# Attention order, FFN input in pieces, whole slices at the start and 40 columns of the last norm on POOL

## The chip, the cores and the metric

One Trainium2 chip, one program on its 8 cores. Each core computes the heads and tokens given to it, without traffic between cores while it runs. The time is device microseconds of the slowest core, taken over several runs.

## What is computed

One layer of a decoder, for a prompt of 1024 tokens and 8 decode tokens per sequence of 8. Cut to what matters:

```python
h = rmsnorm(x, mix_pre_norm)
z = h @ w_in                     # q/k/v of 8 differential heads (A), q/k/v of 3 dilated groups (B), 2 gates
qa, ka, qb, kb = rope_partial(...)          # first quarter of every 64-wide component
oa = diff_finish(softmax(q1 k1) v - lam * softmax(q2 k2) v, subln_w)   # causal; decode over a paged cache
ob = combine_groups(dilated window attention of 3 groups)
m  = sigmoid(g_A) * oa + sigmoid(g_B) * (ob @ w_b_up)
x  = x + rmsnorm(m @ w_out, mix_post_norm)
x  = x + rmsnorm((silu(u[:H]) * u[H:]) @ w_down, ffn_post_norm)        # u = rmsnorm(x) @ w_gu, H = 2816
# rmsnorm(x, g) = x * rsqrt(mean(x * x) + 1e-6) * g
```

## The kernel before, in words

**Work of a core.** A core has all tokens for its share of the heads (TOK = 1032 columns: 8 decode tokens, DEC_T, ahead of 1024 prompt tokens) and 136 tokens of its own (OWN) for gates, output product and FFN. Features lie on the partitions, in KT = 8 slices of 128. The input projection is made in high precision from two halves of each operand: `h = h_hi + h_lo`, `w = w_hi + w_lo`, and three products (L755 for the first block, L809 for all others).

**Start.** SP loads gains (L648) and x slice by slice, each slice as 1024 and as 8 columns (L650, L651); behind slices 0 and 2 it asks for halves of the first two weight blocks (L626). ScalarE makes `h_hi` of a slice (L1009) and the high half of weights (L1002), then a square (L1016); VectorE makes `h_lo` (L1177) and the low half of weights (L1164). TensorE's first block takes, for each slice, six parts of three products into six PSUM areas. POOL zeroes buffers and fetches lambda and the page table (L711 to L716).

**Order of the work.** `prompt_schedule()` writes one list of steps, which every engine walks for its own part. The letters of its strings are: P a product of the projection, D a step of decode attention (score, turn, values), S the scores of a unit (a head of the dilated or differential attention: units 0 to 3 are dilated, 4 to 11 differential), C its exponentials on ScalarE and their combination on VectorE, A the turn (transpose) of its probabilities on TensorE, V the product with the values. `finish()` writes the last part with the gates. Two PSUM buffers `p_z` serve the products in turn (product j waits until product j-2 is evacuated), two buffers `p_t` serve the turns. Before certain steps `next_block` puts the split of the next weight block: twice L1002 on ScalarE and twice L1164 on VectorE. Values are evacuated by ScalarE (L1033), queries and keys by VectorE's rotation (L1256 to L1274). The exponentials of a differential unit (L1097, two of 1024 columns) wait for a bias that VectorE makes (L1327, L1331), those of a dilated unit are L1089. The copies of turned keys are L1070 and L1071, those of turned probabilities L1079, the evacuation of decode values L1119. Cosine and sine tables are turned by TensorE (L797, L800) and copied by ScalarE (L1058).

**Norms and FFN** (`merge_and_ffn`). UPS products, then OUTS products (L1585) go to 4 PSUM banks; ScalarE squares and scales each (L1625, L1626); VectorE adds the squares as they come (L1676); TensorE sums over partitions (L1568), with 14 spare products behind it (L1590), whose result nobody reads; ScalarE takes the root (L1619), VectorE the reciprocal (L1659), multiplies and adds in two halves of 4 slices (L1689, L1692) and makes the FFN input `h2` (L1714). GU products (L1596) start on the first half. A full float32 product of them stands as two records in the trace, so a group of 8 slices is 16. The squares of the new x are reduced at L1665. Behind the DOWN products (L1609) comes the last norm, the same operations on VectorE, and the store of y.

Of the kernel before, what the change touches and what calls it, by code (L numbers as in the profile page):

```python
# [60 lines left out]
PART_MAX = 392  # L61
FIRST = NG
# [114 lines left out]
def prompt_schedule():  # L177
# [41 lines left out]
    scored, combined, turned, valued = (iter(range(UNITS)) for _ in range(4))  # L219

    def run(pattern):
# [3 lines left out]
        for letter in pattern:  # L225
# [22 lines left out]
    def finish():  # L248

        steps = next(pieces) + run("DAS") + [("turn_ob", 0, 0)] + run("VD") + [("own_h", 0, 0)] + run("CD")  # L250
# [4 lines left out]
        steps += [("b_max", 0, 0)] + gates(10, 11) + [("d_norm", 0, 0), ("root", 0, 0)] + gates(11, 12)  # L255
        steps += [("b_turn", 0, 0), ("d_pick", 0, 0), ("o_scale", 0, 0)] + gates(12, 13)
        steps += [("b_part", 0, 0)] + gates(13, 14) + [("b_part", 1, 0), ("sigmoid", 0, 0)] + gates(14, 15)
# [4 lines left out]
    def scaled_in_time(steps):  # L262

        out, pending, since = [], None, 0
        for step in steps:
# [10 lines left out]
            if step[0] == "values":  # L276
# [7 lines left out]
    attention = ["PSPPCSA", "PVPCSA", "PVPCSA", "PVPCA", "PVP", "SPCPAPVP", "SPCPAPVP", "SPCPAPVPP", "SPCPAPVPPP", "SPCPAPVPP",  # L284
                 "SPCPAPVP", "SPCPP"]
    steps += run("".join(attention).replace("P", "PD").replace("DC", "CD"))
    steps += finish()
    assert not [*decode, *first, *scored, *combined, *turned, *valued, *pieces]
# [17 lines left out]
def whole(nc, d, sb, ps, sem, keep, s_shift, s_out, s_vout, s_kout, s_y_out):  # L306
# [7 lines left out]
    with ctx:  # L314
# [42 lines left out]
        dot = sb(ctx, "p_lam_dot", [P, 2])  # L357
        table_f, table_in = (aT[:, 3 + j, 0:32] for j in range(2))
# [40 lines left out]
        b_out = scores[0:ROWS_B, 1, 512:512 + BW]  # L399
        first_ps = [z_ps[0][:, :], z_ps[1][:, :]] + [scores[:, c, b:b + 512] for c in range(2) for b in (0, 512)]  # L400
# [6 lines left out]
        s_hi = sem("p_hi")  # L407
        s_sq = sem("p_squared")
# [202 lines left out]
        hid_two, = homes(val[0], FB - 7)  # L611
        keep.update(m=m_home, gate=gate_home, silu=silu_home, rstd=rstd_home, up=up_home, total=total_home,
# [5 lines left out]
        merge = merge_and_ffn(nc, d, sem, keep, s_y_out)  # L618
        block = ctx.enter_context(nc.Block())

        @block.sync
        def _(sp):
            def load(l, ks=slice(0, KT), s_in=None):
                kind, section, b = loads[l]
# [1272 lines left out]
```

## Time and profile before

| what | value |
|---|---|
| runs | 637.8, 639.98, 640.13 us; median 639.98 |
| the profiled execution's own time | 637.63 us |
| its span, first to last instruction (core 1) | 635.9 us |
| spans of the 8 cores | 627.7 to 635.9 us |
| busy: TensorE, VectorE, ScalarE, POOL | 595.2, 286.4, 164.5, 77.0 us |
| bytes moved | 123.12 MB, mean 194 GB/s |
| shares of the chain that ended last | PE 82%, DVE 6%, DMA 4%, SPq 3%, ACT 3% |

PE is TensorE, DVE VectorE, ACT ScalarE, POOL GpSimd, SP SyncE; L809 is line 809 of the kernel. A row of a timeline has the start in us from the span's start, the duration, the engine, line and operation, what it writes and reads, its size, and in brackets how long the engine stood idle before it and what released it. Timings of the trace are those of one core in one execution.

### The profile page before, as it was taken

How to read it: one execution, taken by the hardware profiler on the slowest of the kernel's cores; microseconds unless marked ns; L12 is line 12 of the kernel's file. 1: busy time of each engine (PE TensorE's matmuls, PEld its weight loads, DVE VectorE, ACT ScalarE, POOL GpSimd, SP SyncE). 2: the span in 40 equal slices, each digit the busy share in tenths (PEclk: the TensorE clock that was granted, in tenths of full speed). 3: DMA queues.
4: the chain of work that ended last, by engine and by line, in shares of the span. 5: the costliest groups of instructions: out<-in, count | busy, mean ns of one | idle time of the engine just before them, and what ended most of it. 6: DMA issues, size and time to landing. Idle time of an engine off the chain costs nothing.

```text
span 635.9 us, 11264 instructions; the slowest of 8 cores (627.7 to 635.9 us)
## 1 busy us (share of the span) xinstructions
PE 595.2 (94%) x4498; PEld 535.8 (84%) x4498; DVE 286.4 (45%) x770; ACT 164.5 (26%) x360; POOL 77.0 (12%) x95
## 2 busy tenths in 40 slices
PE   2899999999998899999999899989999899999995
PEld 2899999998777788888887878867779899999994
DVE  1873566586533552556634563461324532222002
ACT  3841131232232132332332231231323220001110
POOL 3002011111211222333211212100000000000000
PEclk9998999999978999999999999999999999999998
DMA  8947868666505347776634234279936588888880
GB/s 170 257 109 204 226 184 226 212 175 209 166 16 192 101 140 232 240 219 166 213 107 142 85 122 134 74 211 327 386 107 202 168 279 284 287 280 284 293 279 36
DMA packets 75940, 123.12 MB, mean 194 GB/s; under 512 B 6872, under 2 KB 53464, under 8 KB 75456
## 3 DMA queue, kind: packets, MB, share of 16 engines
q1 hardware_dynamic: 65984, 82.97, 42.1%
q0 software_dynamic: 9760, 39.16, 19.5%
q8 instruction: 36, 0.59, 0.4%
q10 hardware_dynamic: 144, 0.26, 0.1%
q14 instruction: 16, 0.13, 0.1%
HBM read 119.87 MB, written 7.96 MB: 201 GB/s over the span
## 4 chain that ended last, share of the span: by engine, by line
PE 82%; DVE 6%; DMA 4%; SPq 3%; ACT 3%; issue 1%; DVEq 0%; ACTq 0%
PE p_z L809 34%; PE p_scores L1596 13%; PE p_scores L1609 6%; PE p_z L817 4%; PE p_t L881 3%; DMA ring<-w_own 3%; PE p_z L926 2%; PE p_scores L1585 2%; PE p_scores L866 2%; PE p_z L898 2%; PE p_z L918 2%; PE p_t L872 2%; PE p_scores L857 2%; PE p_scores L755 2%; DMA p_sinT<-xT 1%
## 5 line engine op out<-in xcount | busy, mean ns | idle before, releaser
L809 PE MATMUL p_z<-h_hi,p_whi 128*128 128x384 f32 (+2 forms) x464 | 153.0, 330 | 0.7 <-DVE p_kT L1259 0.3
L809 PE MATMUL p_z<-h_hi,p_wlo 128*128 128x384 f32 (+2 forms) x464 | 147.9, 319 | 0.0
L809 PE MATMUL p_z<-h_lo,p_whi 128*128 128x384 f32 (+2 forms) x464 | 147.9, 319 | 0.0
L809 PEld LDWEIGHTS p_z<-h_hi,p_whi 128*128 128x128 f32 x464 | 88.1, 190 | 10.1 <-issue 7.3
L809 PEld LDWEIGHTS p_z<-h_lo,p_whi 128*128 128x128 f32 x464 | 88.0, 190 | 0.0
L809 PEld LDWEIGHTS p_z<-h_hi,p_wlo 128*128 128x128 f32 x464 | 87.8, 189 | 0.0
L1596 PE MATMUL p_scores<-p_kT,ring 128*128 128x136 f32 x704 | 82.2, 279 | 1.5 <-DVE p_kT L1714 1.5
L1596 PEld LDWEIGHTS p_scores<-p_kT,ring 128*128 128x128 f32 x704 | 81.8, 190 | 1.9 <-DVE p_kT L1714 1.1
L733 POOL DMA_INDIRECT p_pages<-cache_v,p_rows x32 | 33.1, 1034 | 187.3 <-PE p_z L918 182.7
L733 POOL DMA_INDIRECT p_pages<-cache_k,p_rows x32 | 30.8, 964 | 108.1 <-PE p_z L898 88.5
L1002 ACT ACTIVATE p_whi<-p_raw 128x512 fp32r<-128x512 f32 x56 | 32.4, 625 | 32.7 <-PE p_z L809 19.0
L1164 DVE TENSOR_TENSOR p_wlo<-p_raw,p_whi 128x512 fp32r<-128x512 f32 x56 | 36.2, 684 | 8.3 <-ACT p_whi L1002 8.3
L1256 DVE LOAD_MASK_SELECT p_rot<-p_z x46 | 0.6, 14 | 86.6 <-PE p_z L809 62.7
L1033 ACT ACTIVATE p_vT<-p_z 128x384 f32<-128x384 f32 (+2 forms) x26 | 11.8, 452 | 93.9 <-PE p_z L809 93.9
L926 PEld LDWEIGHTS p_z<-h_own,ring 128*128 128x128 f32 x256 | 31.8, 197 | 5.1 <-issue 5.0
L926 PE MATMUL p_z<-h_own,ring 128*128 128x136 f32 x256 | 33.7, 290 | 0.5 <-DMA ring<-w_own 0.5
L1314 DVE TENSOR_TENSOR p_val<-p_t,p_rstd 128x384 f32<-128x384 f32 (+1 forms) x32 | 15.8, 498 | 34.0 <-PE p_t L834 33.9
L817 PE MATMUL p_z<-p_oA,p_raw 128*128 128x136 f32 x224 | 30.3, 290 | 0.2 <-DVE p_kT L1259 0.2
L817 PEld LDWEIGHTS p_z<-p_oA,p_raw 128*128 128x128 f32 x224 | 28.3, 198 | 1.9 <-DVE p_kT L1259 1.1
L1327 DVE CUSTOM_DVE_ANT_0 p_scores<-p_scores,p_mask 128x1024 f32<-128x1024 f32 (+1 forms) x20 | 25.3, 1299 | 10.2 <-PE p_scores L866 5.2
L1609 PE MATMUL p_scores<-p_val,ring 128*128 128x136 f32 x240 | 29.1, 279 | 0.0
L1609 PEld LDWEIGHTS p_scores<-p_val,ring 128*128 128x128 f32 x240 | 28.4, 190 | 0.0
(254 smaller groups left out, 789.2 us busy)
## 6 DMA issues: line engine op xcount, KB each, us to landing
ring<-w_own SPq DMA_DIRECT2D x94, 512.0 KB, 5.0
p_raw<-w_sections SPq DMA_DIRECT2D x40, 512.0 KB, 6.4
old_win_sample<-state_win POOLq DMA_DIRECT2D x8, 512.0 KB, 7.3
b_kT<-win_kT SPq DMA_DIRECT2D x1, 1664.0 KB, 16.2
p_prob<-xT SPq DMA_DIRECT2D x2, 512.0 KB, 7.7
p_raw<-w_sections SPq DMA_DIRECT2D x4, 256.0 KB, 8.9
p_pages<-xT SPq DMA_DIRECT2D x2, 512.0 KB, 7.5
p_raw<-win_v SPq DMA_DIRECT2D x1, 1024.0 KB, 18.5
```

Of the source, the lines that this page charges most:

```text
L733: pool.indirect_dma_start(pages[l % RING_A][:, j, :], None, src[:, :], bass.IndirectOffsetOnAxis(rows[:, g:g + 1], 0)).then_inc(s_page[l % ...
L755: mm = nc.tensor.matmul(z[:, 0:end - start], w[b][:, k, :], h[:, k, start:end], start=(k == 0 and m == 0), stop=(k == KT - 1 and m == 2))
L809: mm = nc.tensor.matmul(z[:, 0:end - start], w[m % 2][:, k, :], h[:, k, start:end], start=(k == 0 and p == 0), stop=(k == KT - 1 and p == 2))
L817: mm = nc.tensor.matmul(z[:, 0:OWN], w[:, k, :], h_q[:, k, :], start=(k == 0), stop=(k == KT - 1))
L881: mm = nc.tensor.matmul(t[:, 0, :], aT[:, b, :], val[buf][:, at, half * P:(half + 1) * P], start=(b == 0), stop=(b == blocks_of(n) - 1))
L926: mm = nc.tensor.matmul(z[:, 0:OWN], ring[n % RING][:, k * P:(k + 1) * P], h_own[:, k, :], start=(k == 0), stop=(k == KT - 1))
L1002: nc.scalar.activation(w_hi[m % 2][:, ks, :], w[:, ks, :], ACT.Copy).then_inc(s_whi, 1)
L1164: nc.vector.tensor_tensor(w_lo[m % 2][:, ks, :], w[:, ks, :], w_hi[m % 2][:, ks, :].bitcast(F32), ALU.subtract).then_inc(s_wlo, 1)
L1314: nc.vector.tensor_tensor(val[buf][:, at:at + w, cols], t[:, 0:w, :], rstd[:, tiles[0]:tiles[0] + w].unsqueeze(2).broadcast_to([P, w, P]), ...
L1327: nc.vector.tensor_tensor_reduce(src, src, mask[:, 0:columns_of(n)], 1.0, NEG, ALU.add, ALU.max, s[:, MAX + c:MAX + c + 1]).then_inc(s_ste ...
L1596: mm = nc.tensor.matmul(out, w[:, k * P:(k + 1) * P], h2[:, k, :], start=(k == 0), stop=(k == KT - 1))
L1609: mm = nc.tensor.matmul(out, w[:, k * P:(k + 1) * P], hid[f], start=(f == 0), stop=(f == FB - 1))
```

## The change

Five things are changed at once.

1. **Begin.** A slice of x comes in one transfer of 1032 columns, the gains behind slice 0, and the first weight halves are asked for from ScalarE's queue. In `x_in` the 8 decode columns now lie last; POOL makes their `h_hi` and `h_lo`, three small operations per slice, and asks for lambda and the page table behind slice 2. The first weight half is split before slice 0, and slice 0 is made in parts of 640 and 384 columns. TensorE begins with 26 products of ones whose result is dropped (COLD).
2. **Tables.** The first query product stands between the second and the third table.
3. **Attention.** E stands for the exponentials alone and comes right behind S (or behind the turns of the unit before, for dilated units), C is the combination alone. A dilated unit's turn waits for the exponential and no longer for the reciprocal. `DA` becomes `AD`: a turn stands before the decode step. In `finish()` the last turn of the dilated output is first, and gate 12 stands before `b_turn`.
4. **FFN input.** Six PSUM banks in place of four (the two `p_t` are added); `h2 = x * g` and `gy = y * g` are made before the norm is known, and `h2 += gy * rstd` in four pieces of two slices; the first four GU groups run slice by slice next to each other; 8 spare products in place of 14; the mean of the new x stands behind four groups.
5. **Last norm.** Columns 0 to 95 on VectorE, 96 to 135 on POOL.

The diff, cut to its core:

```diff
+COLD = 26
     def run(pattern):
...
             elif letter == "C":
-                u = next(combined)
-                steps += [("exp", u, 0), ("combine", u, 0)]
+                steps.append(("combine", next(combined), 0))
+            elif letter == "E":
+                steps.append(("exp", next(raised), 0))
...
-        steps = next(pieces) + run("DAS") + [("turn_ob", 0, 0)] + run("VD") + [("own_h", 0, 0)] + run("CD")
+        steps = next(pieces) + [("turn_ob", 0, 0)] + run("DASEVD") + [("own_h", 0, 0)] + run("CD")
...
-    steps += [("first", 0, 3), ("first", 0, 4), ("first", 0, 5)] + [("table", 0, i) for i in range(TABLES)]
-    steps += run("PPTPPTPPTPPTPTPTP")
+    steps += [("first", 0, 3), ("first", 0, 4), ("first", 0, 5)]
+    query, *late = run("P")
+    steps += run("BB") + [query] + run("BBB") + late + run("PTPPTPPTPPTPTPTP")
...
-    attention = ["PSPPCSA", "PVPCSA", "PVPCSA", "PVPCA", "PVP", "SPCPAPVP", "SPCPAPVP", "SPCPAPVPP", "SPCPAPVPPP", "SPCPAPVPP",
...
-    steps += run("".join(attention).replace("P", "PD").replace("DC", "CD"))
+    attention = ["PSEPPCSAE", "PVPCSAE", "PVPCSAE", "PVPCA", "PVP", "SEPCPAPVP", "SEPCPAPVP", "SEPCPAPVPP", "SEPCPAPVPPP",
...
+    steps += run("".join(attention).replace("P", "PD").replace("DC", "CD").replace("DA", "AD"))
...
-                sp.dma_start(x_in[k][:, DEC_T:TOK], d["xT"][:, k, 0:SEQ]).then_inc(s_x[k], 16)
-                sp.dma_start(x_in[k][:, 0:DEC_T], d["xT"][:, k, SEQ:TOK]).then_inc(s_x[k], 16)
+                sp.dma_start(x_in[k], d["xT"][:, k, :]).then_inc(s_x[k], 16)
...
+            for k in range(KT):
+                pool.wait_ge(s_x[k], 16)
+                new = x_in[k][:, SEQ:TOK]
+                nc.gpsimd.tensor_scalar(h_hi[:, k, 0:DEC_T], new, gain[:, k:k + 1], None, ALU.mult).then_inc(s_hi_new, 1)
...
+                nc.gpsimd.tensor_scalar(new_x[k % 2], new, gain[:, k:k + 1], None, ALU.mult).then_inc(s_hi_new, 1)
...
+                nc.gpsimd.tensor_tensor(h_lo[:, k, 0:DEC_T], new_x[k % 2], h_hi[:, k, 0:DEC_T].bitcast(F32),
...
+            for _ in range(COLD):
+                nc.tensor.matmul(t_ps[0][:, 0, :], keep["ones"][:, :], keep["ones"][:, :], start=True, stop=True)
...
                 elif kind == "turn_a":
-                    pe.wait_ge(s_a, n + 1)
+                    if n < BH:
+                        pe.wait_ge(s_p, 2 * n + 2)
+                    else:
+                        pe.wait_ge(s_a, n + 1)
...
+            load(act, 0, HALVES_K[0])
+            load(act, 1, HALVES_K[0])
...
+            split(0, 0)
...
+                for at, end in ((0, FIRST_SEQ), (FIRST_SEQ, SEQ)) if k == 0 else ((0, SEQ),):
...
-    BANKS = 4
+    BANKS = 6
...
-        for k in range(2 * KT - 2):
+        for k in range(KT):
...
+        for k in range(KT):
+            if k % PIECE == 0:
+                pe.wait_ge(s_h2, k // PIECE + 1)
+            for out, w in zip(outs, ws):
+                mm = nc.tensor.matmul(out, w[:, k * P:(k + 1) * P], h2[:, k, :], start=(k == 0), stop=(k == KT - 1))
...
+        mean_of(1)
...
+        for j in range(KT // PIECE):
...
+            nc.vector.tensor_tensor(gy[:, ks, :], gy[:, ks, :], rstd[0].unsqueeze(1).broadcast_to([P, PIECE, OWN]),
+                                    ALU.mult).then_inc(s_hr, 1)
...
+            nc.vector.tensor_tensor(h2[:, ks, :], h2[:, ks, :], gy[:, ks, :], ALU.add).then_inc(s_h2, 1)
...
+        for cols in (BY_POOL, BY_DVE):
+            nc.vector.reciprocal(rstd[2][:, cols], rstd[2][:, cols]).then_inc(s_rstd, 1)
...
+        add_part(nc.vector, dve, BY_DVE, s_n, norms, s_x1)
...
+    def gpsimd(pool):
...
+        add_part(nc.gpsimd, pool, BY_POOL, s_np, 0, s_xp)
```

**How the order moves, 1.** ScalarE in unit 5 (differential). `p_dval` is the evacuation of a decode step's values, `p_whi` the weight split, `p_vT` that of a value product, `p_prob` the exponentials. Before:

```order
L1119 ACTIVATE p_dval<-p_z 128x256
L1002 ACTIVATE p_whi<-p_raw 128x512 x2
L1033 ACTIVATE p_vT<-p_z 128x264
L1097 ACTIVATE p_prob,p_st<-p_scores,p_st 128x1024 x2
L1107 ACTIVATE p_dst<-p_dmax,p_dst 128x1
L1113 ACTIVATE p_dprob,p_dst<-p_z,p_dst 128x256
```

And in the changed kernel:

```order
L1161 ACTIVATE p_dval<-p_z 128x256
L1139 ACTIVATE p_prob,p_st<-p_scores,p_st 128x1024 x2
L1037 ACTIVATE p_whi<-p_raw 128x512 x2
L1075 ACTIVATE p_vT<-p_z 128x264
L1149 ACTIVATE p_dst<-p_dmax,p_dst 128x1
L1155 ACTIVATE p_dprob,p_dst<-p_z,p_dst 128x256
```

The exponentials moved ahead of the weight split and of the value product's evacuation. Unit 7 has the same rows; in unit 8 they moved ahead of the split alone, in unit 10 ahead of an evacuation alone.

**How the order moves, 2.** ScalarE at the start. Before:

```order
L1005 ACTIVATE p_rstd_own<-eps 128x1
L1009 ACTIVATE h_hi<-p_prob,norm_gains 128x1032
L1002 ACTIVATE p_whi<-p_raw 128x512 x2
L1016 ACTIVATE p_val<-p_prob 128x1032
L1009 ACTIVATE h_hi<-p_prob,norm_gains 128x1032
L1016 ACTIVATE p_kT<-p_prob 128x1032
```

And in the changed kernel:

```order
L636 DMA p_raw<-w_sections 128x4x128 x2
L1042 ACT_TABLE_LOAD
L1042 ACTIVATE p_rstd_own<-eps 128x1
L1037 ACTIVATE p_whi<-p_raw 128x512
L1048 ACTIVATE h_hi<-p_prob,norm_gains 128x640
L1048 ACTIVATE h_hi<-p_prob,norm_gains 128x384
L1037 ACTIVATE p_whi<-p_raw 128x512
L1058 ACTIVATE p_val<-p_prob 128x1032
```

The first split moved ahead of slice 0, whose first part has 640 columns, and the transfers of the first weights are issued here.

## Rows read from the trace of the kernel before

**Rows 1.** Part 1 of the page, busy time of each engine.

```profile
PE 595.2 (94%) x4498; PEld 535.8 (84%) x4498; DVE 286.4 (45%) x770; ACT 164.5 (26%) x360; POOL 77.0 (12%) x95
```

**Rows 2.** The list of cores, the slowest one.

```profile
core 1: 635.9 us, clock 0.982
```

**Rows 3.** Windows, core 1: busy PE, PEld, DVE, ACT, POOL; clock; DMA share; GB/s.

```profile
170.00:180.00 10.00, 8.19 (x36) 6.15 (x35) 2.73 (x8) 1.94 (x4) 0.00 (x0) 0.83 0.30 108
...
210.00:220.00 10.00, 8.40 (x69) 7.28 (x68) 3.93 (x10) 2.90 (x6) 2.56 (x3) 1.00 0.41 124
```

**Rows 4.** Timeline of the start, ScalarE and TensorE: first block.

```profile
8.02 1.16 ACT L1009 ACTIVATE h_hi<-p_prob,norm_gains 128x1032 fp32r<-128x1032 f32 x1 [5.76 <-DMA p_prob<-xT]
...
11.34 0.56 PE L755 MATMUL p_z<-h_hi,p_whi 128*128 128x264 f32 x1 [11.34 <-DVE p_wlo L1164]
...
25.05 0.39 PE L755 MATMUL p_z<-h_hi,p_whi 128*128 128x264 f32 x1 [1.32 <-DVE h_lo L1177]
...
39.10 0.34 PE L755 MATMUL p_scores<-h_hi,p_wlo 128*128 128x384 f32 x1
```

**Rows 5.** DMA issues: transfers, size of each, median us to landing.

```profile
p_prob<-xT SPq DMA_DIRECT2D x2, 512.0 KB, 7.7
...
p_prob<-xT SPq DMA_DIRECT2D x2, 4.0 KB, 8.9
```

**Rows 6.** Timeline of TensorE, the tables.

```profile
48.30 0.66 PE L797 MATMUL p_t<-ident,p_pages 128*128 128x128 f32 x4 [1.25 <-ACT p_cosT L1058]
```

**Rows 7.** Timeline of TensorE, attention, three waits.

```profile
175.84 0.69 PE L857 MATMUL p_scores<-p_kT,p_qT 64*128 64x512 f32 x1 [1.81 <-ACT p_prob L1089]
...
215.72 0.63 PE L872 MATMUL p_t<-ident,p_prob 128*128 128x128 f32 x4 [1.35 <-DVE p_st L1339]
...
356.07 0.66 PE L872 MATMUL p_t<-ident,p_prob 128*128 128x128 f32 x4 [1.55 <-DVE p_dpT L1384]
```

**Rows 8.** Timeline of ScalarE, VectorE and TensorE, unit 5.

```profile
254.54 1.14 ACT L1002 ACTIVATE p_whi<-p_raw 128x512 fp32r<-128x512 f32 x2
...
258.67 0.17 DVE L1331 TENSOR_SCALAR p_st<-p_st 128x2 f32<-128x2 f32 x1
...
259.25 0.39 ACT L1033 ACTIVATE p_vT<-p_z 128x264 f32<-128x264 f32 x1 [3.57 <-PE p_z L809]
...
261.62 0.21 ACT L1097 ACTIVATION_READ_ACCUMULATOR p_prob<-p_scores,p_st 128x1 f32 x1
...
260.47 0.44 PE L809 MATMUL p_z<-h_hi,p_whi 128*128 128x384 f32 x1
```

**Rows 9.** Timeline of VectorE and TensorE, unit 8.

```profile
346.90 0.17 DVE L1331 TENSOR_SCALAR p_st<-p_st 128x2 f32<-128x2 f32 x1
...
346.98 1.29 DVE L1164 TENSOR_TENSOR p_wlo<-p_raw,p_whi 128x512 fp32r<-128x512 f32 x2
...
349.09 0.44 PE L809 MATMUL p_z<-h_hi,p_whi 128*128 128x384 f32 x1 [0.32 <-DVE p_kT L1259]
```

**Rows 10.** Timeline of VectorE and TensorE, unit 10.

```profile
402.87 0.17 DVE L1331 TENSOR_SCALAR p_st<-p_st 128x2 f32<-128x2 f32 x1
...
404.68 0.44 PE L809 MATMUL p_z<-h_hi,p_whi 128*128 128x384 f32 x1
```

**Rows 11.** Timeline of TensorE, gates and window scores.

```profile
438.71 0.59 PE L941 MATMUL p_z<-b_kT,qsB 128*32 128x512 f32 x1 [0.64 <-DMA b_kT<-win_kT]
```

**Rows 12.** Timeline of VectorE and TensorE, norm before the FFN.

```profile
500.07 1.00 DVE L1659 RECIPROCAL p_pages<-p_pages 128x136 f32<-128x136 f32 x1 [1.00 <-ACT p_pages L1619]
...
505.47 2.13 DVE L1665 TENSOR_REDUCE p_pages<-p_val 128x136 f32<-128x1088 f32 x1
...
505.56 0.61 PE L1596 MATMUL p_scores<-p_kT,ring 128*128 128x136 f32 x3 [0.90 <-DVE p_kT L1714]
```

**Rows 13.** Timeline of VectorE at the end; the groups by form, POOL.

```profile
632.30 0.73 DVE L1692 TENSOR_TENSOR x_own<-x_own,p_kT 128x544 f32<-128x544 f32 x1
...
L724 POOL MEMSET p_pages<- 128x1152 f32 x1 | 1.1, 1065 | 27.6 <-DVE h_lo L1177 27.6
```

More of the change, by code:

```diff
@@ L218, in prompt_schedule @@
     first = iter([("turn_s", b, j) for b in range(2) for j in range(len(A_PARTS))])
-    scored, combined, turned, valued = (iter(range(UNITS)) for _ in range(4))
+    scored, raised, combined, turned, valued = (iter(range(UNITS)) for _ in range(5))
+    tables = iter(range(TABLES))
     def run(pattern):
@@ L234, in run @@
             elif letter == "C":
-                u = next(combined)
-                steps += [("exp", u, 0), ("combine", u, 0)]
+                steps.append(("combine", next(combined), 0))
+            elif letter == "E":
+                steps.append(("exp", next(raised), 0))
+            elif letter == "B":
+                steps.append(("table", 0, next(tables)))
             elif letter == "A":
@@ L357, in whole @@
         dot = sb(ctx, "p_lam_dot", [P, 2])
+        new_x = [sb(ctx, f"p_newx{u}", [P, DEC_T])[:, :] for u in range(2)]
         table_f, table_in = (aT[:, 3 + j, 0:32] for j in range(2))
@@ L619, in whole, with load @@
         block = ctx.enter_context(nc.Block())
+        def load(engine, l, ks=slice(0, KT), s_in=None):
+            kind, section, b = loads[l]
+            n = 3 * section + ("query", "keys", "vals").index(kind)
+            engine.dma_start(raw[l % RAWS][:, ks, :], d["w_sections"][n, :, ks, b * P:(b + 1) * P])\
+                .then_inc(s_in or s_w[l % RAWS], 16)
         @block.sync
         def _(sp):
-            def load(l, ks=slice(0, KT), s_in=None):
-                kind, section, b = loads[l]
-                n = 3 * section + ("query", "keys", "vals").index(kind)
-                sp.dma_start(raw[l % RAWS][:, ks, :], d["w_sections"][n, :, ks, b * P:(b + 1) * P])\
-                  .then_inc(s_in or s_w[l % RAWS], 16)
             def store_own(kind, section):
@@ L1527, in merge_and_ffn @@
     HALVES = (slice(0, KT // 2), slice(KT // 2, KT))
+    BY_DVE, BY_POOL = slice(0, 96), slice(96, OWN)
+    PIECE, TOGETHER = 2, 4
     def product(g):
@@ L1573, in tensor @@
         for j in range(UPS):
+            if j == 4:
+                pe.wait_ge(*keep["oa_turned"])
             out, w = group(j), weights()
@@ L1588, in tensor @@
         mean_of(0)
-        for k in range(2 * KT - 2):
+        for k in range(KT):
             nc.tensor.matmul(keep["spare"][:, 0:OWN], keep["ones"][:, :], m[:, k % KT, :], start=True, stop=True)
-        for g in range(GUS):
+        outs, ws = [], []
+        for g in range(TOGETHER):
+            outs.append(group(G_GU + g))
+            ws.append(weights())
+            unit += 1
+        for k in range(KT):
[3 more added lines that the diff above has]
+                mm = nc.tensor.matmul(out, w[:, k * P:(k + 1) * P], h2[:, k, :], start=(k == 0), stop=(k == KT - 1))
+                if k == KT - 1:
+                    mm.then_inc(s_y, 1)
+        mean_of(1)
+        for g in range(TOGETHER, GUS):
             out, w = group(G_GU + g), weights()
             for k in range(KT):
-                if g == 0 and k % (KT // 2) == 0:
-                    pe.wait_ge(s_h2, 2 * k // KT + 1)
                 mm = nc.tensor.matmul(out, w[:, k * P:(k + 1) * P], h2[:, k, :], start=(k == 0), stop=(k == KT - 1))
@@ L1598, in tensor @@
             unit += 1
-            if g == 1:
-                mean_of(1)
         for j in range(DOWNS):
```

139 lines of the change are left out of this document (96 added, 43 removed).

## The prediction

> **What bounds the kernel now.** I read the totals first. TensorE is busy for 595.2 us of 635.9 [rows 1], so two things can shorten the program: the 41 us in which it has no work, and the stretches in which its work runs at a lower clock. The list of cores shows the second: core 1, the slowest, has a mean granted clock of 0.982 [rows 2]. In the view of 10 us windows the one from 170 to 180 has 0.83 [rows 3]: at 1.2 GHz in place of 2.4 all through it would have 0.50, so it holds 3.4 us of half clock, in which 1.7 us of work are lost. Core 1 has five windows like it, the next one among them; the window from 210 to 220 has 1.00 [rows 3].
>
> Then I read TensorE's timeline for each stretch that the edits touch, and beside it the engine that ends the wait: the start [rows 4], the tables [rows 6], three waits of the attention for an exponential, its sum or a turned decode probability [rows 7], and the norms behind the two output products [rows 11, 12].
>
> **Begin.** Slice 0 of x reaches ScalarE at 8.02, its first product starts at 11.34 and the last one of this stage at 39.10 [rows 4], which ends about 39.3: 28 us. The five slices from 25.05 on take 14.2 us, 2.84 each, so eight at this pace are 22.7 us. What the stage loses is half clock at its start and waits, such as the 1.32 us before 25.05 [rows 4]. Now three things come earlier. A slice counted as landed with its 4 KB piece, which took 8.9 us where the 512 KB piece took 7.7 [rows 5]; one transfer saves about 1.2 us. The first weight halves are split while the slice is awaited, so that between slice and first product each of the two engines has 640 columns, and no longer 1032 (1.16 us on ScalarE, rows 4) and a split. I take 9.5 for the first product; 8.3 is the end if all of it is saved, 11.3 if nothing is. The 26 dropped products run before it and let the clock rise beforehand. 9.5 and 22.7 make 32.2; with the wait of 1.3 for a slice and 0.3 for the small pieces the stage ends at 33.8. **Gain 5.5** (3.4 if the start stays at 11.3 and only the clock is gained; 7.5 if no slice is waited for). The pieces made on POOL are 8 columns each. Their only bound here is its memset of 1152 columns, 1.06 us [rows 13]; even three such per slice stay near the slice's own 2.84, so I cost them at nothing.
>
> **Tables.** TensorE waits 1.25 us for ScalarE's copy of a table [rows 6]. The query product, moved in between, covers that: **gain 1.25**. What it delays is the tables' own copies, which the first rotation awaits, and that stands behind the query product today as well.
>
> **Attention, the waits removed.** The exponential of a dilated unit now stands ahead of the key copies on ScalarE, so the score product at 175.84 no longer waits 1.81 us [rows 7]. At 215.72 the turn waits 1.35 us for VectorE's reciprocal, which it no longer needs: it now waits for the exponential alone. At 356.07 a turn stood behind a decode step that waited 1.55 us [rows 7]; it now goes first. **Gain 1.81 + 1.35 + 1.55 = 4.7.** The lower bound is nothing for the last, if the decode step waits behind the turn as long as before; the turn itself is 0.66 us of work [rows 7] that now lies in that wait, so about half of this gain is the surer part.
>
> **Attention, the waits added.** This is the largest cost, and it hides in an order. In units 5, 7 and 8 the exponentials now stand ahead of the two halves of the weight split, and in 5, 7 and 10 ahead of the evacuation of a value product. ScalarE works in order, and the exponentials wait for VectorE's bias. In unit 5 that bias ends at 258.84; the split had been done at 255.7, long before [rows 8]. Now ScalarE stands idle until 258.84, then has two exponentials (2.28 us from 259.54 to 261.82 by the row at 261.62 and its like), the split of 1.14 and the evacuation of 0.39 [rows 8]: 262.65. TensorE's value product starts at 260.47 today, and it needs that evacuation for its PSUM buffer. **Added 2.2.** Unit 7 repeats the rows: 2.2 again. In unit 8 the bias ends at 347.07, and behind exponentials and split stand VectorE's low halves (1.29 for two) and its rotation, which TensorE awaits already today with 0.32 us [rows 9]. From the end of the low halves, 348.27, to that product at 349.09 is 0.82. So 347.07 + 2.28 + 1.14 + 0.65 for the second low half + 0.82 is 351.96, **added 2.9**. In unit 10 there is no split: 403.04 + 2.28 + 0.39 is 405.7 against 404.68 [rows 10], **added 1.05**. The sum is 8.35. It would be 0 if the buffers had slack that I don't see, and 12 if each wait were followed by the products that then come in one lump. I take the rows' own sum, as each term is a chain of durations that stand in the trace. In the other units the exponential does not move past a split or an evacuation.
>
> **Finish.** The wait for the turned output goes, but the score against the window keys waits for its transfer at 438.71 with 0.64 us [rows 11], and transfers here start from one earlier product. What is saved ahead of 438.71 is given back there: 0, and at most a gain of 0.6. Its gate moved before the turn of the decode probabilities is worth nothing, since it needs the buffer of another gate that ScalarE empties after the same exponential.
>
> **FFN input.** Today the reciprocal ends at 501.07 [rows 12] and three operations of 0.72 us follow for each half, so TensorE waits again 0.90 us before 505.56 [rows 12]; the run is as if its groups had started without a gap at 504.6. Now two operations on two blocks each (about 0.44 us, between 0.30 for one block and 0.72 for four) give pieces at 502.0, 502.9, 503.7 and 504.6. A group's 16 records at 0.117 us are 1.88 us, four groups 7.5, so the four end at 509.6. The mean of the squares then waits: VectorE's four operations of 0.72 after 504.6, ScalarE's square of about 0.7 and the reduction of 2.13 [rows 12] end at 510.35. Group 4 starts at 510.6 against 512.4: **gain 1.8** (0.9 if a piece is late, 2.6 if the mean isn't).
>
> **Last norm.** The last four operations take 0.73 each, until 633.03 [rows 13]. For 96 of 136 columns I take 0.56 each, after a reciprocal in two parts of together 1.1: the end is 632.5, **gain 0.55**, if POOL's four operations on 160 elements keep up. With 1.06 each, as its memset has [rows 13], they end 0.9 later than today.
> The Trainium skill (GPSIMD Engine Reference, section 3.1) gives 4497 ns for an elementwise operation of 2048 fp32 elements on that engine and 2293 on VectorE, 1.96 times as long; an estimate by that page is some 0.6 us for 160 elements, and the gain of this term would stand. No row here shows such an operation.
>
> **Sum.** -5.5 - 1.25 - 4.7 + 8.35 - 1.8 - 0.55 = -5.45 us. The profiled execution took 637.63 us (span 635.9), which gives 632.2. Its time lies 2.35 below the median of the runs, 639.98; the four executions have a mean of 638.9, and I predict **633.4**. The half-clock windows I leave as they are: those near the tables, 174 and 356 should go, and the four new waits are likely to bring as many.
>
> **The rivals.**
> *More half clock.* Each wait that is added is followed by one window more, and those of the start remain: three beyond my balance, 5.1 us, 638.5. For it: the 0.83 windows stand around the wait at 175.84. Against: the one at 215.72, nearly as long, leaves its window at 1.00 [rows 3, 7]. Chance 0.12.
> *The start is not earlier.* The first weights, now asked for beside slice 0, take its bandwidth. The first product then stays at 11.3, and the sum loses 1.8: 635.2. For it: the transfers already take 7.7 us for one slice. Against: the halves are only 256 KB each, and the slice stands first in its own queue. Chance 0.10.
> The Trainium skill (DMA: Bandwidth & Descriptors, section "Issuing engines are not separate DMA queues") says that transfers of all issuing engines run on the same 16 DMA engines, and that issuing from several saves only the issue. That rule speaks for this rival.
> *The exponentials cost less.* VectorE's bias comes earlier since the score product before it does, or the awaited buffer has slack: half of 8.35 remains, 629.2. Or the windows of half clock go with the waits and none come: three of 1.7 less, 628.3. Together 0.20.
> *The other side: slower.* Each of the four new waits is 1 to 3 us long, as the one at 175.84, which is followed by two windows, 3.4 us lost [rows 3, 7]. If all four are, that is 13.6 us, 647.0. It decides from three such waits on (10.2 us, 643.6). Against it is again the wait at 215.72, whose window is full. Chance 0.05.
> *The edit does nothing at the start* (the dropped products don't raise the clock before the first slice, as they end too early): this is inside the range of the first term, 1.5 us less gain.
>
> **How the numbers follow.** My forecast has 0.53, with 631 to 636 as its own range. Below it lies 0.20, above it 0.27. A measurement of this kernel can tell about 0.5%, 3.2 us: faster means under 636.8, slower over 643.2. Faster is nearly all of the forecast (0.49), of the cheap case (0.19) and of the late start (0.08): 0.76. Slower is 0.05, the rest 0.19. The range of 8 in 10 reaches from 627.5, the cheap case with a wider start, to 639, the case with more half clock.
>
> **What would show it.** First product at 8.3 to 10.5 and the first block done at 33 to 35.5, with a clock of 1.0 in its first windows; no wait at the tables above 0.3; none before the scores of dilated unit 2; in units 5, 7, 8 and 10 ScalarE idle before its exponential, and TensorE waiting 1 to 3 us for ScalarE or VectorE behind it, where it waits for 0.3 at most today; TensorE's FFN groups starting about 2 us earlier after the norm, with 0.7 before the mean; the last sum on VectorE and POOL within 0.5 us of each other. I am wrong if the new waits are missing, if the start gives less than 3 us, or if the windows at 0.83 number more than seven or fewer than two on the slowest core.

## The result, and the profile after

The changed kernel takes 646.24 us (median of four runs), the kernel before 639.57: ratio 1.0108, 95% interval 1.0082 to 1.0133. It is slower by 1.1%, where I forecast 1% faster; 646.24 lies outside 627.5 to 639.0. One of the four runs took 679.24 us, with the cores of one die at a lower granted clock; such runs are left out of the ratios and of the medians below, and without it the median here is 645.71 (645.42 to 646.76). Its profiled execution took 645.71 us, with a span of 643.9 on core 5. The page after:

```profile
span 643.9 us, 11390 instructions; the slowest of 8 cores (633.8 to 643.9 us)
PE 602.0 (93%) x4538; PEld 544.9 (85%) x4538; DVE 291.7 (45%) x788; ACT 164.3 (26%) x361; POOL 98.2 (15%) x123
...
PE 80%; DVE 6%; DMA 4%; ACT 3%; POOL 2%; issue 2%; SPq 2%; ACTq 0%; DVEq 0%
```

POOL now stands in the chain with 2%, where it had no share, and is busy for 98.2 us where it was for 77.0, though it has only 28 short instructions more.

I cut the span of every core at the same events of TensorE (first product, last product of the first block, first scores of units 0 and 4, first gate, first UPS and GU product, last mean) and took the mean over the 8 cores, in us. The last columns are three of the experiments below.

| stretch | before | after | after - before | f4 | f2 | h5 |
|---|---|---|---|---|---|---|
| to the first product | 11.40 | 10.42 | -0.98 | 11.01 | 10.48 | 11.31 |
| first block | 27.28 | 29.91 | +2.63 | 27.58 | 25.88 | 27.57 |
| to the scores of unit 0 (tables) | 106.65 | 104.87 | -1.78 | 105.38 | 104.94 | 107.18 |
| units 0 to 3 | 79.60 | 76.32 | -3.28 | 75.85 | 75.85 | 79.55 |
| unit 4 to the gates | 196.06 | 205.34 | +9.28 | 193.34 | 193.46 | 205.38 |
| gates | 52.76 | 52.06 | -0.70 | 52.01 | 52.19 | 52.61 |
| UPS to GU | 25.40 | 24.08 | -1.32 | 24.08 | 24.08 | 25.40 |
| GU to the last mean | 124.66 | 124.15 | -0.51 | 124.18 | 124.15 | 124.66 |
| last mean to the end | 7.71 | 13.40 | +5.69 | 7.74 | 7.46 | 7.69 |
| end | 631.54 | 640.56 | +9.0 | 621.17 | 618.50 | 641.36 |

Three stretches lost time: the first block, units 4 to 11, and the end. The six others gained 8.6 us together.

**The first block.** POOL's and VectorE's timelines of core 5 with slices 0 and 3 (start, duration, engine, line, operation, and in brackets the idle time before it and what ended it):

```profile
8.46 0.31 POOL L733 TENSOR_SCALAR h_hi<-p_prob,norm_gains 128x8 fp32r<-128x8 f32 x1 [5.39 <-DMA norm_gains<-gains]
...
16.10 0.76 POOL L740 DMA_DIRECT2D p_aT<-page_table  x1
...
19.01 0.57 POOL L744 DMA_DIRECT2D p_aT<-lambda_k  x1
19.58 2.47 POOL L733 TENSOR_SCALAR h_hi<-p_sinT,norm_gains 128x8 fp32r<-128x8 f32 x1
22.15 2.27 POOL L735 TENSOR_SCALAR p_newx<-p_sinT,norm_gains 128x8 f32<-128x8 f32 x1
24.50 1.08 POOL L737 TENSOR_TENSOR h_lo<-p_newx,h_hi 128x8 fp32r<-128x8 f32 x1
...
19.56 1.28 DVE L1222 SCALAR_TENSOR_TENSOR h_lo<-p_sinT,norm_gains,h_hi 128x1024 fp32r<-128x1024 f32 x1
20.76 1.23 DVE L1213 TENSOR_TENSOR p_val<-p_val,p_kT 128x1032 f32<-128x1032 f32 x1
```

And TensorE's, same core:

```profile
10.75 0.36 PE L787 MATMUL p_z<-h_hi,p_whi 128*128 128x264 f32 x1 [2.09 <-DVE h_lo L1222]
...
25.63 0.59 PE L787 MATMUL p_z<-h_hi,p_whi 128*128 128x264 f32 x1 [4.34 <-POOL h_lo L737]
```

The reader is to see one operation at two durations. On 8 columns it takes 0.31 us while VectorE is idle, and 2.47 us beside VectorE's unbroken operations: it ends at 22.05, just behind the second of the two VectorE operations shown (20.76 + 1.23 = 21.99). Ahead of slice 3 stand in addition six issues of transfers, 16.10 to 19.58. TensorE waits 4.34 us for the result, and the product behind it takes 0.59 us, where the one at 10.75 took 0.36; the granted clock of the window from 20 to 30 is 0.74.

**Units 4 to 11.** In unit 5, ScalarE and then TensorE (answers to rows 8):

```profile
254.79 1.11 ACT L1139 ACTIVATE p_prob<-p_scores,p_st 128x1024 f32<-128x1024 f32 x1 [4.22 <-DVE p_st L1380]
...
256.99 1.14 ACT L1037 ACTIVATE p_whi<-p_raw 128x512 fp32r<-128x512 f32 x2
258.02 0.38 ACT L1075 ACTIVATE p_vT<-p_z 128x264 f32<-128x264 f32 x1
...
258.46 0.44 PE L841 MATMUL p_z<-h_hi,p_whi 128*128 128x384 f32 x1 [1.98 <-ACT p_vT L1075]
```

ScalarE stands idle for 4.22 us with the split behind it. In units 7, 8 and 10 TensorE's products wait likewise (answers to rows 9 and 10), and the windows behind units 7 and 8 lose clock:

```profile
313.71 0.44 PE L841 MATMUL p_z<-h_hi,p_whi 128*128 128x384 f32 x1 [2.31 <-ACT p_vT L1075]
...
353.54 0.69 PE L841 MATMUL p_z<-h_hi,p_whi 128*128 128x384 f32 x1 [3.26 <-DVE p_kT L1308]
...
411.18 0.45 PE L841 MATMUL p_z<-h_hi,p_whi 128*128 128x384 f32 x1 [0.95 <-ACT p_vT L1075]
```

```profile
310.00:320.00 10.00, 7.69 (x48) 6.81 (x47) 3.58 (x9) 4.60 (x11) 1.87 (x2) 0.83 0.61 200
350.00:360.00 10.00, 6.74 (x30) 6.46 (x23) 5.58 (x16) 2.67 (x7) 2.09 (x2) 0.66 0.33 107
```

(Windows of core 5: length, busy time of PE, PEld, DVE, ACT, POOL, granted clock, DMA share, GB/s.) 0.66 is 6.8 us of half clock, in which up to 3.4 us of work are lost (less where TensorE was waiting anyway).

**The end.** VectorE and POOL after the last mean at 630.54, core 5 (answers to rows 13):

```profile
633.12 0.76 DVE L1832 TENSOR_TENSOR x_own<-x_own,p_kT 128x384 f32<-128x384 f32 x1
633.81 0.88 DVE L1829 TENSOR_TENSOR p_kT<-p_kT,p_pages 128x384 f32<-128x384 f32 x1
634.72 0.76 DVE L1832 TENSOR_TENSOR x_own<-x_own,p_kT 128x384 f32<-128x384 f32 x1
...
634.35 0.72 POOL L1832 TENSOR_TENSOR x_own<-x_own,p_kT 128x160 f32<-128x160 f32 x1
```

VectorE's additions on 384 elements take as long as those on 544 took, and are done 4.94 us after the mean, against 4.87 before: the split of the columns brings nothing. Then the span goes on for 8.4 us, to 643.9, where before it ended 2.9 us after VectorE.

No engine works in these 8.4 us, but POOL's instruction queue does. The queue of each engine has an instruction DRAIN behind its last work in the kernel. POOL's on core 5, and below it the one on core 1 of the kernel before (count, duration in ns as minimum, median and maximum, first and last start in us):

```profile
L320 POOLq DRAIN x1: 6687/6687/6687, 635.3 to 635.3; - x1
...
L314 POOLq DRAIN x1: 10337/10337/10337, 398.5 to 398.5; - x1
```

It starts 0.2 us behind POOL's last operation and ends at 641.95. Only then, at 642.1, stand the semaphore instructions with which all other queues go on, and 1.8 us later the span ends. The DRAINs of the other queues take under 0.6 us each. Before, POOL's last work lay at 400 us, so that its DRAIN, though longer, was over 225 us ahead of the end.

### The profile page after: what moved, and what is told of

The parts are those of the page before. It is cut to its first block, busy times and chain, and to the rows that moved or that the text cites. A ratio compares the mean times of both kernels' runs of the same rounds, so it can differ in the third digit from the quotient of the medians.

```text
span 643.9 us, 11390 instructions; the slowest of 8 cores (633.8 to 643.9 us)
## 1 busy us (share of the span) xinstructions
PE 602.0 (93%) x4538; PEld 544.9 (85%) x4538; DVE 291.7 (45%) x788; ACT 164.3 (26%) x361; POOL 98.2 (15%) x123
## 4 chain that ended last, share of the span: by engine, by line
PE 80%; DVE 6%; DMA 4%; ACT 3%; POOL 2%; issue 2%; SPq 2%; ACTq 0%; DVEq 0%
PE p_z L841 33%; PE p_scores L1666 7%; PE p_scores L1677 5%; PE p_t L1666 4%; PE p_z L849 4%; PE p_t L916 3%; DMA ring<-w_own 2%; PE p_z L961 2%; PE p_scores L898 2%; PE p_z L953 2%; DMA p_cosT<-xT 2%; PE p_scores L787 2%; PE p_z L933 2%; PE p_scores L1644 2%; PE p_t L1677 2%
## 5 line engine op out<-in xcount | busy, mean ns | idle before, releaser
L841 PE MATMUL p_z<-h_hi,p_whi 128*128 128x384 f32 (+2 forms) x464 | 155.1, 334 | 8.9 <-ACT p_vT L1075 5.2
L841 PE MATMUL p_z<-h_hi,p_wlo 128*128 128x384 f32 (+2 forms) x464 | 150.2, 324 | 0.0
L841 PE MATMUL p_z<-h_lo,p_whi 128*128 128x384 f32 (+2 forms) x464 | 150.2, 324 | 0.0
L841 PEld LDWEIGHTS p_z<-h_hi,p_whi 128*128 128x128 f32 x464 | 89.7, 193 | 20.2 <-issue 7.7
L841 PEld LDWEIGHTS p_z<-h_lo,p_whi 128*128 128x128 f32 x464 | 89.6, 193 | 0.0
L841 PEld LDWEIGHTS p_z<-h_hi,p_wlo 128*128 128x128 f32 x464 | 89.5, 193 | 0.0
L1666 PE MATMUL p_scores<-p_kT,ring 128*128 128x136 f32 x416 | 49.3, 279 | 0.0
L1666 PEld LDWEIGHTS p_scores<-p_kT,ring 128*128 128x128 f32 x416 | 48.7, 190 | 0.0
L849 PE MATMUL p_z<-p_oA,p_raw 128*128 128x136 f32 x224 | 28.7, 281 | 0.2 <-DVE p_kT L1308 0.2
L916 PEld LDWEIGHTS p_t<-p_val,p_aT 128*128 128x128 f32 x208 | 24.1, 192 | 5.2 <-DVE p_val L1363 2.4
```

Source lines behind the costliest of these rows:

```text
L841: mm = nc.tensor.matmul(z[:, 0:end - start], w[m % 2][:, k, :], h[:, k, start:end], start=(k == 0 and p == 0), stop=(k == KT - 1 and p == 2))
L849: mm = nc.tensor.matmul(z[:, 0:OWN], w[:, k, :], h_q[:, k, :], start=(k == 0), stop=(k == KT - 1))
L916: mm = nc.tensor.matmul(t[:, 0, :], aT[:, b, :], val[buf][:, at, half * P:(half + 1) * P], start=(b == 0), stop=(b == blocks_of(n) - 1))
L1666: mm = nc.tensor.matmul(out, w[:, k * P:(k + 1) * P], h2[:, k, :], start=(k == 0), stop=(k == KT - 1))
```

## The experiments

Ratios are to the kernel before on the same chip.

**e1 to e4: undo the three suspects, one by one and together.** e1 gives the last norm to VectorE again (`invert(2)`, `add_normed(2, ...)`, no POOL part). e2:

```diff
-    attention = ["PSEPPCSAE", "PVPCSAE", "PVPCSAE", "PVPCA", "PVP", "SEPCPAPVP", "SEPCPAPVP", "SEPCPAPVPP", "SEPCPAPVPPP",
-                 "SEPCPAPVPP", "SEPCPAPVP", "SEPCPP"]
-    steps += run("".join(attention).replace("P", "PD").replace("DC", "CD").replace("DA", "AD"))
+    dilated = ["PSEPPCSAE", "PVPCSAE", "PVPCSAE", "PVPCA", "PVP"]
+    differential = ["SPCPAPVP", "SPCPAPVP", "SPCPAPVPP", "SPCPAPVPPP", "SPCPAPVPP", "SPCPAPVP", "SPCPP"]
+    steps += run("".join(dilated).replace("P", "PD").replace("DC", "CD").replace("DA", "AD"))
+    steps += run("".join(differential).replace("P", "PD").replace("DC", "CD").replace("DA", "AD").replace("C", "EC"))
```

e3 moves POOL's six transfers from behind slice 2 to its start; e4 is all three.

> The changed kernel with the last norm wholly on VectorE again. Its profile ends 8.8 us after POOL's last addition (core 1: 631.83 to 640.7; core 5: 635.07 to 643.9), where the kernel before ends 2.9 us after VectorE's. Theory A (work on POOL at the end holds the end of the program): from the last mean to the end 7.7 us again in place of 13.4, the time about 5.5 us under the changed kernel's 646.2, near 640.7. Theory B (the stores of y or the clock make the tail): 13 us stay, 645.7 to 646.5.

Measured: 639.58 us, ratio 1.0001 (0.9981 to 1.0021), by the ratios 6.8 us under the changed kernel, and 5.9 in the stretch from the last mean to the end. In its profile (core 3) VectorE ends at 636.20 and the span at 638.8. Theory A holds.

> The changed kernel with the exponentials of units 4 to 10 back at their old place, directly ahead of the combination. Theory A (ScalarE, held for the bias ahead of the split and the evacuations, makes the waits of 1.98, 2.31, 3.26 and 0.95 us in units 5, 7, 8 and 10, and half-clock windows behind them): the four waits go (8.5 us) and two to three half-clock windows (3 to 5 us), about 11 us less, near 635. Theory B (the waits would have come anyway, from turns put ahead of decode steps or from the later exponential): gain under 4 us, 642 to 646.

Measured: 634.34 and 635.26 us, two runs and too few for an interval, against 639.54 before: 11 to 12 under the changed kernel, as Theory A said. In its trace the stretch from unit 4 to the gates is 193.3 to 193.4 us on all eight cores, where the changed kernel has 205.34 in the mean, and the four waits are gone. The half-clock windows at 310 and 350 stand in none of its cores, and in none of f1, f2 and f4, which have the same order.

> The changed kernel with POOL's six small transfers (lambda, page table) issued at its start as before, not behind slice 2. In the changed kernel they hold POOL from 16.1 to 19.6, and TensorE waits 4.3 us for POOL's h_lo of slice 3. Theory A (the place of the issues is what matters): the wait of 4.3 shrinks by 3.5, the first block ends about 3 us earlier, 643. Theory B (POOL's operations on 8 columns, 0.31 us alone and 2.2 to 2.5 us beside VectorE, are the limit by themselves): three of them per slice take 4 to 5 us, the wait stays or is spread, gain 0 to 1.5 us.

Measured: 651.49 us, ratio 1.0185 (1.0137 to 1.0233): slower than the changed kernel by 5. Neither theory had the time longer. On core 2 the slices arrive late (slice 1 at 16.35, slices 2 to 5 between 12.4 and 19.3 us after their issue), and the slow operations then set a pace of 4.7 us a slice:

```profile
16.35 0.31 POOL L738 TENSOR_SCALAR h_hi<-p_prob,norm_gains 128x8 fp32r<-128x8 f32 x1 [5.50 <-DMA p_prob<-xT]
...
33.17 2.18 POOL L740 TENSOR_SCALAR p_newx<-p_val,norm_gains 128x8 f32<-128x8 f32 x1
...
37.87 2.18 POOL L740 TENSOR_SCALAR p_newx<-p_qT,norm_gains 128x8 f32<-128x8 f32 x1
```

Four cores end the block at 45.2 to 51.4, four at 39.3 to 44.8. The place of the six transfers can't be the cause by itself: the kernel before and f4 issue the same six at POOL's start, and there no piece of slices 2 to 5 takes more than 13.8 us to land. What differs is the rest of the changed start, with one transfer for a slice; which part of it brings the late slices no run shows.

> All three of these edits together. If the costs are separate, their gains add up: 5.5 + 11 + 3 under Theory A of each, 627; by the B of the start 629. If they cover one another it stays above 632.

Measured: 633.11 us, 0.9909 (0.9879 to 0.9938). With the start of e3 (first block until 41.0 to 49.6) it is nonetheless faster than before; the start is what is left.

**f1 to f4: the start, on the base of e1 and e2 together.** f1 has the changed start. f2 takes POOL out of it: x lies in memory with its 8 decode columns first, so one transfer still brings a slice, and ScalarE and VectorE make all 1032 columns:

```diff
-                nc.gpsimd.tensor_scalar(h_hi[:, k, 0:DEC_T], new, gain[:, k:k + 1], None, ALU.mult).then_inc(s_hi_new, 1)
...
+            pool.wait_ge(s_x[2], 16)
...
-                    nc.scalar.activation(h_hi[:, k, DEC_T + at:DEC_T + end], x_in[k][:, at:end], ACT.Copy,
+                    nc.scalar.activation(h_hi[:, k, at:end], x_in[k][:, at:end], ACT.Copy,
```

f3 is f2 with two transfers for a slice, f4 has the start of the kernel before.

> The changed kernel with the last norm on VectorE and the exponentials of units 4 to 10 in their old place; the start is the changed one. Against e4_three_undone it differs only in the place of POOL's six small transfers, behind slice 2. Theory A (they disturb the slices when they come first, as e3 took 5 us more than the changed kernel): first block done at 37 to 42 us, in e4 at 41 to 50, so 3 to 5 us under e4, about 629. Theory B (the difference of e3 and e4 was chance of that batch): the same as e4, 633.

Measured: 627.70 us, 0.9837 (0.9803 to 0.9871); first block until 38.9 to 42.5 on the eight cores. Theory A on the place of the transfers holds for this start: by the ratios 4.6 us under e4, and the first block ends 4.6 us earlier in the mean of the cores.

> As f1, but POOL makes nothing of h: x lies with its 8 decode columns first also in memory, one transfer for a slice, and ScalarE and VectorE make all 1032 columns. Theory A (POOL's operations on 8 columns beside VectorE, 2.2 us where they take 0.31 alone, hold TensorE): no wait for POOL, first block done at 34 to 36, 3 to 5 us under f1, about 625. Theory B (the slices themselves arrive late, 12 us from issue to landing): the wait goes over to ScalarE's slice, gain under 1.5 us.

Measured: **622.73 us, 0.9754 (0.9727 to 0.9782)**, the fastest version here; first block until 35.4 to 38.4. It is 5.0 us under f1, and in the mean of the cores its first block ends 4.5 us earlier (36.4 against 40.8). No wait for POOL is left; in f1 they are 2.7 to 4.5 us a core. Theory A, with one reserve: what went is POOL's operations and with them the six issues that stood ahead of those of slice 3, which k3 takes apart.

> As f2 with two transfers for a slice, 1024 and 8 columns, as in the kernel before. If the single transfer of 4128 bytes a row is the cause of late slices (12 to 19 us against 7 to 10), this is faster than f2 by 2 us or more; if the small transfers cost what the prediction says, slower by about 1 us.

Measured: 626.42 us, 0.9814 (0.9787 to 0.9842), first block until 35.2 to 42.1. The second transfer of 4 KB costs 3.7 us against f2, where the prediction had 1.2 for it. Of this the mean of the cores has less: the first product comes 1.6 us later (12.04), and the first block ends 1.5 us later.

> As f1 with the whole start as before (no dropped products, two transfers, weights behind slice 0 in SP's queue, no POOL work). What is left of the change: tables, the exponentials of the dilated units, turns ahead of decode steps, finish, FFN pieces. By the parts of the traces: tables -1.5, dilated -2 to -4, turns -1.5, FFN -1.8: 8 us under the kernel before, 631 to 633. If f1 is above it, the changed start costs time even without its end effects; by the prediction it would be 5.5 us above f1.

Measured: 626.82 us, 0.9827 (0.9787 to 0.9868), 4 to 6 us below what I expected. f1 is above it by 0.9 us, with intervals that overlap: the changed start gains nothing with POOL in it, and 4.1 us (f2) without. To the end of the first block, in the mean of the cores, f1 is 2.2 us behind f4 and f2 2.2 ahead of it.

**h1, h3, h5, h6: one part alone.** h1, h5 and h6 start from the kernel before, h3 from f2 with `COLD = 0`. h1 adds

```diff
+    def gpsimd(pool):
+        pool.wait_ge(s_x1, 3)
+        nc.gpsimd.memset(total[2][:, 0:8], 0.0)
```

> The kernel before with one thing added: when the first half of the last norm is added, POOL sets 8 columns of a spent buffer to zero. Nobody waits for it. Theory A (any work of POOL at the very end makes the program end some 8.8 us after it, as POOL still has to close its own queue): POOL's operation lies near 631.6, the span ends near 640.4, 4.5 us more than before, about 643. Theory B (the tail of the changed kernel came from the split norm's stores or slower additions): no change, 638 to 640.

Measured: 643.10 us, 1.0072 (1.0045 to 1.0099). POOL and VectorE of core 1, whose span is 640.4:

```profile
631.23 0.10 POOL L1744 MEMSET p_pages<- 128x8 f32 x1 [230.30 <-DVE x_own L1693]
...
631.83 0.72 DVE L1693 TENSOR_TENSOR x_own<-x_own,p_kT 128x544 f32<-128x544 f32 x1
```

The queue's DRAIN on the same core:

```profile
L314 POOLq DRAIN x1: 6815/6815/6815, 631.2 to 631.2; - x1
```

0.10 us of work that nobody waits for moves the end to 9.0 us after it. Theory A is shown, effect and cause: POOL's DRAIN takes 6.8 us on all eight cores, and 6.7 on all eight of the changed kernel, e2 and e3, the runs with the divided norm. In every other run it stands some 230 us ahead of the end and lasts 9.2 to 11.0 us. What POOL does during it no run shows.

> f2_no_pool_whole without the 26 dropped products. If they give the clock as predicted, the first slices run at half pace for 3.4 us and 1.5 to 2 us are lost: 624.5. If the later waits for slices swallow that, as the slices' arrival sets the stage, no change: 622.7.

Measured: 622.36 us, 0.9759 (0.9677 to 0.984): f2 within the interval. The dropped products bring nothing that can be told. They do raise the clock, as predicted: the second product of the block takes 0.28 us in f2 and 0.42 here. But on five of f2's eight cores the window from 10 to 20 then falls to 0.83, and the first block ends at 36.4 in f2 and at 35.6 here, in the mean of the cores.

> The kernel before with only the exponentials of units 4 to 10 put right behind the scores. By the prediction's term, 8.35 us of waits in units 5, 7, 8 and 10, and half-clock windows as in the changed kernel (3 to 5 us): 12 us slower than before, about 651. If instead the waits depend on the turns that were moved ahead of decode steps, less than half of it: under 644.

Measured: 648.03 us, 1.016 (1.0103 to 1.0217), 10 us over the 638.02 before. Unit 4 to the gates takes 205.38, +9.3, with the same waits as in the changed kernel (core 1, the same four products):

```profile
263.79 0.44 PE L811 MATMUL p_z<-h_hi,p_whi 128*128 128x384 f32 x1 [1.99 <-ACT p_vT L1035]
...
319.22 0.44 PE L811 MATMUL p_z<-h_hi,p_whi 128*128 128x384 f32 x1 [2.31 <-ACT p_vT L1035]
...
357.71 0.44 PE L811 MATMUL p_z<-h_hi,p_whi 128*128 128x384 f32 x1 [3.29 <-DVE p_kT L1261]
...
415.88 0.44 PE L811 MATMUL p_z<-h_hi,p_whi 128*128 128x384 f32 x1 [0.96 <-ACT p_vT L1035]
```

> The kernel before with the FFN input in pieces, six banks and eight spare products alone. The prediction has 1.8 us for it, and the traces of the changed kernel show 1.3 between the first UPS product and the first GU product and 0.5 behind: 1.8 us under the kernel before, 637.5. If the gain is given back in the weights' transfers (they arrive at a fixed rate), 0.

Measured: 637.48 us against 638.02, a ratio of 0.9994 (0.9968 to 1.0021): 1.8 us is less than these runs can tell, as the interval holds both no gain and 2.0 us. The stretches of the traces show it, 1.3 + 0.5 in every core that has the edit.

**k2 to k4: what in the start costs.** k2 is the kernel before with three POOL operations per slice on a scratch buffer; k3 is f1 with the six small transfers issued by SP behind the constants; k4 is f2 with `load(sp, b, HALVES_K[0])` behind slice 0 in place of ScalarE's two issues.

> The kernel before, and POOL makes three operations on 8 columns of a scratch buffer for each slice of x, which nobody reads or waits for. Theory A (VectorE's operations hold POOL's back, not their place in the chain): 0.2 to 0.4 us each while VectorE is idle, 1 to 2.5 us each beside its unbroken work from slice 3 on, and no change of the time beyond 1 us, as TensorE doesn't wait for them. Theory B (POOL's operations slow VectorE): VectorE's h_lo takes longer than 1.28 us and the first block ends over 1 us later.

Measured: 639.51 us, 1.0009 (0.9978 to 1.004). Core 3, an operation of slice 2 beside an idle VectorE, and the three of a later slice beside a busy one:

```profile
19.14 0.31 POOL L730 TENSOR_SCALAR p_aside<-p_aside,norm_gains 128x8 f32<-128x8 f32 x1 [2.49 <-DMA p_cosT<-xT]
...
25.19 2.20 POOL L730 TENSOR_SCALAR p_aside<-p_aside,norm_gains 128x8 f32<-128x8 f32 x1 [0.39 <-DMA p_val<-xT]
27.48 2.26 POOL L732 TENSOR_SCALAR p_aside<-p_aside,norm_gains 128x8 f32<-128x8 f32 x1
29.82 1.09 POOL L734 TENSOR_TENSOR p_aside<-p_aside 128x8 f32<-128x8 f32 x1
...
27.21 1.29 DVE L1191 SCALAR_TENSOR_TENSOR h_lo<-p_val,norm_gains,h_hi 128x1032 fp32r<-128x1032 f32 x1
```

The first operation takes seven times as long here too, on data that has nothing to do with the rest, and VectorE's operation stays at 1.29: Theory A.

> As f1_two_undone, with the six small transfers issued by SP behind the slices and the constants, so that POOL's pieces of slice 3 aren't queued behind 3.5 us of issues. Theory A (the slow operations alone set a pace of some 4.7 us per slice, against 2.84 of TensorE): the first wait for POOL shrinks from 4.3 us, others take its place, the first block ends at most 2 us earlier, 626 to 628. Theory B (the issues were the cause): the whole difference to f2, 5.5 us, goes, 623.

Measured: 627.05 us, 0.9817 (0.9772 to 0.9862), between f1 and f2 and nearer to f1: first block until 37.4 to 42.6. TensorE's waits for POOL are 2.9 to 3.8 us a core, against 2.7 to 4.5 in f1 and none in f2. In the mean of the cores the block ends at 38.8, 2.0 us before f1 and 2.4 after f2; by the ratios the two parts are 1.3 and 4.0 us. The issues look like the smaller part and the slow operations like the larger, but the intervals of k3 overlap with both neighbours.

> As f2_no_pool_whole, but the first halves of the weights come from SP's queue behind slice 0, as before. If asking from ScalarE's queue gives an earlier first product (9.2 to 11.4 in f2): about 11 to 12 here and 1 to 2 us slower than f2. If both share the same bandwidth and nothing is gained: the same as f2, 622.7.

Measured: 622.84 us, 0.9769 (0.9712 to 0.9826), the first product at 9.2 to 11.2 as in f2 (9.1 to 12.1). ScalarE's queue brings nothing. The Trainium skill (DMA: Bandwidth & Descriptors, section "Issuing engines are not separate DMA queues") says that the transfers of all issuing engines run on the same 16 DMA engines, so that issuing from several saves only the time of the issue. This run agrees.

## Why the prediction was wrong, point by point

- **Begin, -5.5: this step failed.** Measured +1.65 (-0.98 and +2.63 of the table), 7.1 us off. The sentence that failed is "even three such per slice stay near the slice's own 2.84, so I cost them at nothing": I bounded POOL's operations by its memset, which reads nothing, and they take up to 2.5 us each beside VectorE (k2 and the rows above). Together with the issues ahead of them they cost 5.0 us of the time, 4.5 of the block (f1 against f2). The rest of the miss is the gain itself, which was put too high: without POOL it is 4.1 us of the time (f2 against f4), but 2.2 to the end of the first block, which is what the term adds up. The bounds of 3.4 and 7.5 don't follow from the term's own parts either: a first product at 11.3 leaves 3.7, and no wait for a slice makes it 6.8. The single transfer was under-priced (f3), the dropped products and ScalarE's queue were given a gain that they don't show (h3, k4).
- **Tables, -1.25:** measured -1.78 in the mean of the cores, half-clock windows at 40 among them. The waits at the tables are gone.
- **Waits removed, -4.7:** of them -3.16 lies in units 0 to 3, where -3.28 was measured. From unit 4 on f4 has 2.7 us less than before; 1.55 of it is the wait at 356.07, which is gone.
- **Waits added, +8.35:** the mechanism and its sizes were right: 1.98, 2.31, 3.26 and 0.95 us, 8.5, against 2.2, 2.2, 2.9 and 1.05 predicted. The half clock behind them was mis-sized: I let it cancel against windows that go. From f2 (193.46) to the changed kernel (205.34) it is 11.9 us, so 3.4 us are left beside the waits, and I put them down to the windows at 310 and 350, which f2 doesn't have.
- **Finish, 0:** -0.70. **FFN input, -1.8:** -1.32 and -0.51, right.
- **Last norm, -0.55: this step failed, with the wrong sign.** Measured +5.69. POOL kept up, so what I put as the risk did not occur; the cost came from a place that I hadn't priced, POOL's DRAIN of 6.7 us, which any work of POOL at the end puts behind the last operation (h1).
- **The rivals.** The other side was named, with 647.0 and a chance of 0.05, and the time came out near it, but for another reason: its mechanism, two half-clock windows behind each new wait, has only 3.4 of the 13.6 us. That 647.0 is so near was luck. The two terms with POOL in them, 7.1 and 6.2 us off, were no rival at all.
- **Half-clock windows:** I said that as many would come as go; more came. Core 5, with 0.991 before, has a granted clock of 0.970, and eight windows below 1.00: four between 10 and 50 (0.74 to 0.92), two at 190 and 200, and those at 310 and 350, the last one at 630, behind the work, not counted. Together they hold as much half clock as eight windows of 0.83 (1.36 against 0.17 each), and more than seven was what I had named as a sign of being wrong.

In the mean of the cores the forecast of -5.45 stands against +9.0: of the 14.5 us between them, 7.1 are the start, 6.2 the end and 2.5 the stretch of units 4 to 11, and the other parts gave 1.4 back. So the sum failed in two of its terms, both with POOL in them, and mis-sized a third. Of the change, the parts on tables, dilated units, turns, gates and FFN are worth 11 us of 638 (f4); what was added to them took it away and 7 more.

## What to carry to other kernels

Before an engine with nothing to do is given a small share of the work, look whose port and whose end of program it touches: 24 operations on 8 columns, with the issues ahead of them, cost 5.0 us, and 4 operations at the end 5.7. In an order that an engine walks strictly, an operation must not be moved up past ready work when its own operand isn't there yet: here ready splits waited behind exponentials for 4 us. And a bundle of edits is to be tried by its parts, since the best version (f2, 2.5% faster than before) is this change without three of its parts, and the whole made the kernel slower.

## What the runs showed of the hardware

- A POOL operation on 8 columns that reads SBUF took 0.20 to 0.31 us alone and 1.1 to 2.5 us beside back-to-back VectorE operations with two SBUF inputs, whatever its data (after, k2). The longest reached over two VectorE operations, and VectorE's own stayed at 1.28 to 1.29. The Trainium skill (SBUF — State Buffer, section "SBUF: two separate sides") calls the port pair that VectorE and GpSimd share an exclusive lock, held for the whole instruction, also by a VectorE operation with two SBUF inputs against a GpSimd operation that reads SBUF. The traces agree that the two hold each other up: in the last norm VectorE's operations on 384 elements took 0.56 us and, beside POOL's, 0.76 and 0.88.
- The program of a core ended 8.9 (after) and 9.0 us (h1) after POOL's last operation when that was late, of which POOL's DRAIN took 6.7 and 6.8, and 2.6 to 2.9 us after VectorE's when POOL had long been idle.
- POOL's multiplications and additions on 160 elements took 0.52 us while VectorE was idle and 0.71 to 0.84 beside it. The prediction's estimate from the Trainium skill (GPSIMD Engine Reference, section 3.1) was 0.6, and lies between.
- Six transfers of 0.5 to 32 KB, five of which spread one row over all partitions, issued at the start, went with slices 2 to 5 that landed up to 20 us after their issue (e3, e4), and not above 12.4 us in f1, where they were issued later. With the slices in two transfers (before, f4) the same six at the start went with at most 13.8 us in slices 2 to 5. Which part of the changed start brings it, and why to some cores more than to others, stays open.
